# Convolution layers: gate products behind the a and b products, a fourth tap group on TensorE, weight parting on GpSimd

### Which function is being tuned?

```python
CONV_WIDTH_2 = 31
LN_EPS = 1e-5

def conv_branch(h, w_in, dw, db, ln_g, ln_b, w_out):
    a, b, gate = jnp.split(h @ w_in, 3, axis=-1)
    y = a * jax.nn.sigmoid(b)
    y = depthwise_conv(y, dw, db)
    y = jax.nn.silu(layernorm(y, ln_g, ln_b))
    return (y * jax.nn.silu(gate)) @ w_out
```

### What was edited?

- The loop makes the a and b products only; the eight gate products follow it. The order of the weight blocks follows.
- The taps of the last tile, the mean's product and the variance's product are placed behind gate products 0, 2 and in the middle of 5. The last gate product goes to the bank of the statistics.
- GpSimd sums the tiles of Z one by one (`gather`), so the mean takes one product; squares are summed on VectorE, so the variance takes one.
- Four tap groups (16 taps) on TensorE, 15 taps on VectorE. In the second layer VectorE works on 512 columns at once, with two running sums.
- GpSimd parts all weight blocks of these layers. Its program parts, gathers and builds diagonals in a fixed order.
- The block of the statistics is gone; the last gate is applied in the block of the output products, where ScalarE splits first and rounds the first two weight blocks behind.
- In the scan stage some waits between instructions of one engine go by the engine's own chain.

The diff, cut to its core:

```diff
-NGRP = 3
+NGRP = 4
...
-    tri = [("conv_w_in_2", 0, 8 * part + m) for m in range(8) for part in (0, 1, 2)]
-    stage("conv0", tri)
+    def conv_in(j):
+        return [("conv_w_in_2", j, 8 * part + m) for m in range(8) for part in (0, 1)] + [("conv_w_in_2", j, 16 + m) for m in range(8)]
+
+    stage("conv0", conv_in(0))
...
+                if behind is not None and behind[0] == k:
+                    behind[1](pe)
...
                 def _(a):
+                    if split and not splits_first:
+                        round_block(a, PSTART[stage] + 2)
                     if split:
+                        split[0](a, base_hi, base_low)
+                    if splits_first:
                         round_block(a, PSTART[stage] + 2)
-                        split[0](a, base_hi, base_low)
...
+            def gate_area(m):
+                return PS[:, (2, 0, 1)[m % 3] * 1024:(2, 0, 1)[m % 3] * 1024 + width] if m < DT - 1 else TAPS_PS
+
+            def gate(v, k):
+                v.wait_ge(silued, past + k + 1)
+                v.wait_ge(g_read, past + k + 1)
+                vtt(Z[:, k, 0:width], Z[:, k, 0:width], G[:, k, 0:width]).then_inc(gated_, 1)
+
+            def evict_gate(a, m):
+                a.wait_ge(blocks_done, first + 2 * DT + m + 1)
+                act(G[:, m, 0:width], gate_area(m), ACT.Silu).then_inc(g_read, 1)
+
+            def last_gate_and_high(a, base, base_low):
+                for k in range(DT):
+                    if k == 3:
+                        evict_gate(a, DT - 1)
+                    a.wait_ge(gated_, past + k + 1)
+                    act(Hh[:, k, 0:width], Z[:, k, 0:width], ACT.Copy).then_inc(split_hi, 1)
+
+            def last_gate_and_low(v, base, base_low):
+                for k in range(DT):
+                    if k == 4:
+                        gate(v, DT - 1)
+                    v.wait_ge(split_hi, base + k + 1)
+                    vtt(Hl[:, k, 0:width], Z[:, k, 0:width], Hh[:, k, 0:width].bitcast(F32), ALU.subtract).then_inc(split_low, 1)
...
                 def _(pe):
+                    def mean(pe):
+                        pe.wait_ge(z_gathered, (DT - 1) * (j_ + 1))
+                        product(TAPS_PS, C("ones"), ZACC, width, True, True).then_inc(z_summed, 1)
+
                     for m in range(DT):
-                        for part, read in enumerate((a_read, b_read, g_read)):
+                        for part, read in enumerate((a_read, b_read)):
                             if m >= 1:
                                 pe.wait_ge(read, past + m)
-                            if part == 2 and m == 0:
-                                mod_turn(pe, first_third, 7 * 512 + 256, MOD_ROWS)
                             tile_product(pe, PS[:, part * 1024:part * 1024 + width], width,
                                          fresh=input_fresh if m == 0 and part == 0 else None,
                                          mods=(6, (3, 5), 5 * 512) if m == 0 and part == 0 else (0, (), 0))
-                            if m >= 1 and part == 1:
-                                tensor_taps(pe, m - 1)
-                    tensor_taps(pe, DT - 1)
-                    pe.wait_ge(a_read, past + DT)
-                    for k in range(DT):
-                        pe.wait_ge(taps_added, past + k + 1)
-                        last = product(PS, C("ones"), Z[:, k, :], width, k == 0, k == DT - 1)
-                    last.then_inc(z_summed, 1)
+                        if m == 0:
+                            mod_turn(pe, first_third, 7 * 512 + 256, MOD_ROWS)
+                        else:
+                            tensor_taps(pe, m - 1)
+                    for m in range(DT):
+                        if m == 1:
+                            pe.wait_ge(a_read, past + DT)
+                        if m == 2:
+                            pe.wait_ge(b_read, past + DT)
+                        if 3 <= m < DT - 1:
+                            pe.wait_ge(g_read, past + m - 2)
+                        if m == DT - 1:
+                            pe.wait_ge(stats_made, 2 * j_ + 2)
+                        tile_product(pe, gate_area(m), width, behind=(3, S.total) if m == 5 else None)
+                        if m == 0:
+                            tensor_taps(pe, DT - 1)
+                        if m == 2:
+                            mean(pe)
...
+                    def gate_and_round(m):
+                        evict_gate(a, m)
+                        round_block(a, first + 2 * DT + m + 3)
+
                     input_scalar(a)
                     mod_copy(a, first_third, 5 * 512, MOD_ROWS)
                     for m in range(DT):
-                        base = PSTART[stage] + 3 * m + 1
-                        round_block(a, min(base + 1, PSTART[stage] + 3 * DT))
+                        round_block(a, first + 2 * m + 2)
                         if m >= 2:
                             a.wait_ge(s_free, 2 * past + nh * (m - 1))
-                        a.wait_ge(blocks_done, base)
+                        a.wait_ge(blocks_done, first + 2 * m + 1)
                         act(sa[:, m % 2, 0:width], PS[:, 0:width], ACT.Copy).then_inc(a_read, 1)
-                        round_block(a, min(base + 2, PSTART[stage] + 3 * DT))
-                        a.wait_ge(blocks_done, base + 1)
+                        round_block(a, first + 2 * m + 3)
+                        a.wait_ge(blocks_done, first + 2 * m + 2)
                         act(sb_[:, m % 2, 0:width], PS[:, 1024:1024 + width], ACT.Sigmoid).then_inc(b_read, 1)
-                        round_block(a, min(base + 3, PSTART[stage] + 3 * DT))
-                        a.wait_ge(blocks_done, base + 2)
-                        act(G[:, m, 0:width], PS[:, 2048:2048 + width], ACT.Silu).then_inc(g_read, 1)
-                    round_block(a, PSTART[stage] + 3 * DT + 2)
+                    round_block(a, first + 2 * DT + 2)
+                    for m in range(3):
+                        gate_and_round(m)
+                    a.wait_ge(z_summed, j_ + 1)
+                    act(ME[:, 0:width], TAPS_PS, ACT.Copy, scale=1.0 / D).then_inc(stats_made, 1)
+                    for m in range(4):
+                        S.square(a, m)
+                    gate_and_round(3)
+                    for m in range(4, DT):
+                        S.square(a, m)
+                    gate_and_round(4)
+                    a.wait_ge(sq_used, S.base + DT)
+                    alink(act(RST[:, 0:width], TAPS_PS, ACT.Ln, scale=1.0 / D, bias=EPSC[LN_EPS]))
+                    act(RST[:, 0:width], RST[:, 0:width], ACT.Exp, scale=-0.5).then_inc(stats_made, 1)
+                    for k in range(DT):
+                        a.wait_ge(z_scaled, past + k + 1)
+                        act(Z[:, k, 0:width], Z[:, k, 0:width], ACT.Silu, scale=V("conv_ln_g_2", past + k),
+                            bias=V("conv_ln_b_2", past + k)).then_inc(silued, 1)
+                        if k == 1:
+                            gate_and_round(5)
+                    gate_and_round(6)
...
+                    def gather(m):
+                        if m >= 1:
+                            g.wait_ge(taps_added, past + m + 1)
+                            if m >= 2:
+                                g.wait_ge(z_gathered, (DT - 1) * j_ + m - 1)
+                            nc.gpsimd.tensor_tensor(ZACC, Z[:, 0, 0:width] if m == 1 else ZACC, Z[:, m, 0:width], ALU.add).then_inc(z_gathered, 1)
+
+                    part_block(g, first + 2)
                     nc.gpsimd.memset(YP, 0.0).then_inc(padded, 1)
+                    build_diagonals(g, 0)
                     for m in range(DT):
-                        build_diagonals(g, m)
+                        part_block(g, first + 2 * m + 2)
+                        gather(m - 2)
+                        if m + 1 < DT:
+                            build_diagonals(g, m + 1)
+                        part_block(g, first + 2 * m + 3)
+                    gather(DT - 2)
+                    part_block(g, first + 2 * DT + 3)
+                    gather(DT - 1)
+                    part_block(g, first + 3 * DT + 1)
...
                     for m in range(DT):
-                        part_block_vector(v, PSTART[stage] + 3 * m + 2)
                         if m >= 1:
                             vector_taps(v, m - 1, 0)
-                        part_block_vector(v, PSTART[stage] + 3 * m + 3)
                         if m >= 1:
                             vector_taps(v, m - 1, 1)
-                        part_block_vector(v, PSTART[stage] + min(3 * m + 4, 3 * DT))
                         v.wait_ge(a_read, past + m + 1)
                         v.wait_ge(b_read, past + m + 1)
                         if m >= 2:
...
                             vector_taps(v, m - 1, 2)
                     for s in range(3):
                         vector_taps(v, DT - 1, s)
-                    part_block_vector(v, PSTART[stage] + 3 * DT + 2)
...
```

(105 more changed lines are left out.)

### What does the profiler show before the change?

The page is one execution under the profiler, slowest core; times in us unless marked ns, Lnnn a source line. Parts: engine busy times, 40 slices in busy tenths (PEclk is TensorE's granted clock), DMA queues, the critical chain, the costliest instruction groups (busy, mean ns, idle before and its releaser), DMA issues. The chain is left out here.

```text
span 2906.6 us, 66292 instructions
## 1 busy us (share of the span) xinstructions
PE 2582.3 (89%) x28644; PEld 1975.9 (68%) x28644; DVE 1550.6 (53%) x2689; ACT 1137.2 (39%) x1795; POOL 764.6 (26%) x436
## 2 busy tenths in 40 slices
PE   7998899979899996888888887979999999898987
PEld 5776587847578785777777775857788655576645
DVE  4634578883741313566666663334540366525995
ACT  4534332242453432454455443243422344423333
POOL 2413200002212125555445540122323200041201
PEclk9999899999789897899999998999999999998998
DMA  4224444333444442111111001542312100144431
GB/s 155 83 71 137 138 112 112 86 113 113 167 148 157 152 147 69 36 47 45 44 53 53 31 15 35 198 152 73 109 59 82 56 1 1 60 132 141 135 90 58
DMA packets 83661, 266.38 MB, mean 92 GB/s; under 512 B 11824, under 2 KB 12848, under 8 KB 82992
## 3 DMA queue, kind: packets, MB, share of 16 engines
q1 hardware_dynamic: 74160, 237.00, 25.4%
q10 hardware_dynamic: 9216, 25.17, 2.2%
HBM read 203.08 MB, written 36.70 MB: 82 GB/s over the span
## 5 line engine op out<-in xcount | busy, mean ns | idle before, releaser
L373 PE MATMUL ps<-h_parts_conv,w_parts_one 128*128 128x512 f32 x3168 | 581.3, 345 | 15.6 <-DVE h_parts_conv L359 13.8
L373 PEld LDWEIGHTS ps<-h_parts_conv,w_parts_one 128*128 128x128 f32 x3168 | 496.2, 191 | 104.8 <-DVE h_parts_conv L359 15.8
L373 PE MATMUL ps<-scratch_scan 64*64 64x64 f32 (+1 forms) x16704 | 382.8, 235 | 100.5 <-issue 58.4
L373 PEld LDWEIGHTS ps<-scratch_scan 64*64 64x64 f32 x16704 | 345.2, 137 | 145.0 <-issue 113.7
L441 POOL TENSOR_TENSOR w_parts_rwkv_out<-ring,w_parts_rwkv_out 128x1024 fp32r<-128x1024 f32 x78 | 186.4, 2391 | 785.7 <-ACT w_parts_rwkv_out L370 785.7
L441 POOL TENSOR_TENSOR w_parts_one<-ring,w_parts_one 128x1024 fp32r<-128x1024 f32 x82 | 202.6, 2473 | 684.9 <-ACT w_parts_one L370 684.7
L370 ACT ACTIVATE scratch_scan<-ps 128x384 f32<-128x384 f32 x560 | 239.4, 494 | 339.0 <-PE ps L373 182.9
L367 DVE SCALAR_TENSOR_TENSOR scratch_conv<-scratch_conv,vec 128x256 f32<-128x256 f32 (+1 forms) x656 | 332.5, 582 | 0.2
L373 PE MATMUL ps<-h_parts_attn,w_parts_rwkv_out 128*128 128x512 f32 (+1 forms) x1536 | 327.2, 372 | 1.1 <-DVE h_parts_attn L367 1.1
L373 PEld LDWEIGHTS ps<-h_parts_attn,w_parts_rwkv_out 128*128 128x128 f32 x1536 | 262.9, 188 | 58.7 <-issue 9.6
L370 ACT ACTIVATE w_parts_rwkv_out<-ring 128x1024 fp32r<-128x1024 f32 x104 | 109.6, 1057 | 366.1 <-PE ps L373 335.7
(11 more groups left out here) (218 smaller groups left out, 3317.7 us busy)
## 6 DMA issues: line engine op xcount, KB each, us to landing
ring<-in_weights SPq DMA_DIRECT2D x311, 512.0 KB, 3.8
rwkv_spill<-scratch_conv ACTq DMA_DIRECT2D x64, 384.0 KB, 2.3
stream<-rwkv_spill SPq DMA_DIRECT2D x64, 384.0 KB, 3.7
scratch_conv<-scratch_conv SPq DMA_DIRECT2D x128, 103.1 KB, 2.2
scratch_conv<-scratch_conv SPq DMA_DIRECT2D x128, 67.4 KB, 2.0
x_spill<-stream SPq DMA_DIRECT2D x2, 3072.0 KB, 11.5
y_spill<-scratch_scan SPq DMA_DIRECT2D x8, 384.0 KB, 2.6
scratch_rwkv_out<-y_spill SPq DMA_DIRECT2D x8, 384.0 KB, 6.2
```

What stands on the lines that cost most here:

```text
L373: return nc.tensor.matmul(o, l, r, start=start, stop=stop)
```

### How long did it take before?

| | |
|---|---|
| median of 3 | 2900.85 us |
| lowest, highest | 2898.05, 2907.89 us |
| the profiled execution | 2908.4 us, span 2906.6 us |
| mean granted clock of TensorE | 0.949 of full speed |
| TensorE busy (PE) | 2582.3 us (89%) |
| VectorE (DVE) | 1550.6 us (53%) |
| ScalarE (ACT) | 1137.2 us (39%) |
| GpSimd (POOL) | 764.6 us (26%) |

### What happened to the run time?

New time over old: 1.0135, so slower.

| | before | after |
|---|---|---|
| median | 2900.62 us (4 runs) | 2939.97 us (4 runs) |
| lowest, highest | 2898.05, 2907.89 us | 2937.14, 2948.26 us |
| span of the profiled execution | 2906.6 us | 2938.1 us |
| mean granted clock of TensorE | 0.949 | 0.942 |
| VectorE busy | 1550.6 us | 1515.4 us |

The changed kernel takes 1.0135 of the time before, 95% interval [1.0112, 1.0158]: 39 us slower. The profiled execution of the kernel before was a long one: it took 2908.4 us, 7.8 us above its median, while the profiled execution of the changed kernel took 2939.9 us, its median. The two spans therefore differ by less than the medians.

What follows compares the result with a forecast made beforehand. TensorE was taken as full in both convolution loops. Layer ends (-46 us), the fourth tap group (+18) and twelve stalls at 5.6 us (+67) took 2901 to 2940 us, shaded to 2935, range 2898 to 2962.

Steps and rivals of the forecast that it cites:

- The stall's length: Both layers' loops: before a(m+1) TensorE idles for a build (about 1.3 us) plus a parting (2.39 us), with signals 3.9 us.
- The slow clock behind a stall: Work on TensorE after each of twelve stalls: a stall costs 1.7 us more, 5.6 us with its idle time.
- The fourth tap group: TensorE in both layers, eight tiles each: an added third of 4.08 and 2.79 us, 11 + 7 us.
- The ends of the layers: Ends of both layers: fewer statistics products, with seven gate products under the statistics, give back 24 and 22 us.
- The parting off VectorE: Both layers' loops: removing weight parting from VectorE is off the path, since TensorE is full there; no gain counted.
- The forecast's other terms: Everything except the stalls: layer ends give back 46 us, the fourth tap group adds 18, net 28 us faster.
- The sum: Whole kernel: 2901 - 28 + 67 = 2940 us, shaded to 2935 us.

### Why was the prediction right, and where it was off?

The main cause of the 39 us is GpSimd's program order together with a two-deep buffer. In the loop GpSimd builds the diagonals of tile m+1 and only then parts the weights of a(m+1). The build overwrites what the taps of m-1 read, so it waits for them, and these taps are the last work of TensorE before a(m+1). TensorE therefore stood idle for a build and a parting in twelve of the sixteen tiles of the two layers, 6 x 3.89 us and 6 x 3.79 us, and worked at a lower clock behind eleven of the twelve stalls. With the parting put first the kernel took 2892.3 us, 0.996 of the time before [0.9944, 0.9976], where the changed kernel takes 1.0135 [1.0112, 1.0158]: 51 us less by that one exchange of two statements. With a third buffer of diagonals and the order unchanged it took 2896.6 us, 0.9973 [0.9963, 0.9984], 47 us less. The two take away different halves of the cause and agree.

Point by point:

- **The stall's length.** 3.9 us were forecast, from a build of 1.3 us and a parting of 2.39 us. It was 3.89 and 3.79 us. The build took 1.05 us and the parting some 2.5 us (two in a row took 5.02 us); the rest, 0.3 us in the first layer, is the handing over between the engines. The build was put too long by 0.25 us, the parting and the hand-over a little too short, and the errors made up for each other.
- **The slow clock behind a stall.** 1.7 us each were forecast, from one wait of the kernel before. The surplus was 11.2 + 8.9 = 20.1 us, 1.7 us each in the mean; the granted clock behind a stall was 0.66, then 0.84, then full. The page "TensorE: Matmul & The Clock Gate" of the Trainium skill, section "What's actually happening", names two clocks, 1.2 GHz when idle and 2.4 GHz when busy; the rows agree, as mixes of the two. Stalls and slow clock together made 66.1 us, against 67 in the sum. That the mean was hit is luck in part: single stalls of 3.8 to 3.9 us cost from nothing to 2.7 us of slow products, and in the trace of the kernel with three tap groups those of the second layer cost 2.6 us each.
- **The fourth tap group.** 11 + 7 us on TensorE were forecast, and 10.3 + 6.9 us are in the trace. As a price of the change this step failed: with three groups again, and all else changed, the kernel took 1.0138 [1.0118, 1.0158], as long as with four. In the first layer the stalls grew by 3.8 us, up to 5.41 us each, and two new ones made 4.6 us, most likely because the four taps that return to VectorE hold GpSimd up. In the second layer the stalls stayed as they were, but the products behind them took 6.7 us more, at a granted clock of 0.50 behind one of them; the reason for that is open.
- **The ends of the layers.** 24 and 22 us were forecast to come back. The traces leave 19.2 us for the first; the 27.0 us of the second hold 2.45 us from its loop, and 4.0 us of new waits for the tap stack in that loop stand against them, which the forecast did not have. In the first layer 9.48 us are a wait for a modulation block: it needs the ring slot of the second output weight block, which ScalarE rounds only behind eight splits. With that rounding first, the wait was 2.53 us. In time the gain could not be resolved (1.0132 [1.011, 1.0153]).
- **The parting off VectorE.** The forecast took TensorE as full in both loops and put this at nothing, from a row of the first layer. In the second layer of the kernel before that was wrong: VectorE was busy for 19.5 to 19.9 of 20 us, and TensorE waited for its parting four times, 2.45 us in all. One of these waits, and 20 us around it (busy of PE, PEld, DVE, ACT, POOL, then the clock):

```profile
2747.90 5.75 PE L373 MATMUL ps<-h_parts_conv,w_parts_rwkv_out 128*128 128x512 f32 x24 [0.98 <-DVE w_parts_rwkv_out L359]
...
2740.00:2760.00 20.00, 19.02 (x95) 13.52 (x94) 19.54 (x43) 7.21 (x8) 3.96 (x2) 1.00 0.47 136
```

- **What is left without the stalls.** The forecast's other terms promise 28 us less than the kernel before; the repaired kernels gain 0.4 and 0.3%, 12 and 8 us. With the parting put first, VectorE was busy for 19.8 to 19.9 of 20 us in the second layer's loop, though it had lost the parting and four of its taps, and TensorE waited 11.1 us there for tap stacks, and 8.0 instead of 3.1 us at the end of the first layer. VectorE's 512-wide taps took 1216 ns beside GpSimd's work, against 739 ns in a stretch without it; that the difference is waiting for GpSimd is inferred.
- **The sum.** It stood at 2940 us and was shaded to 2935; the median is 2940.0 us. The two layers together lost 41 us by the traces, where the sum had 39 (67 - 28). The ends and the new waits together gave back 3.8 us less than forecast, and the tap group and the stalls cost 1.7 us less. That the last digits agree is luck in part. The traces also differ by 10 us in the other direction in the stages between the layers. The profiled execution of the kernel before was itself 7.8 us above its median, and the edit of the scan, alone, gave 0.9995 [0.9985, 1.0005], so much of this is variation between executions.

### What carries over to other kernels?

When work goes to an engine that runs in order, read what it waits for in front of each piece, and when TensorE reaches the same points: a cheap helper (a 1 us build) placed ahead of an urgent piece (a 2.4 us parting) hands its own wait on to it. Put the urgent piece first or give the helper one more buffer; either one was worth 47 to 51 us here. And price a short stall with the slow products behind it: 3.8 us of idleness cost 5.5 us in the mean. Check each stage by rows of its own before calling an engine off its path: in the kernel before, VectorE had some room in the first loop (up to 18.6 of 20 us busy) and hardly any in the second (19.5 of 20).

### What did the runs show of the hardware?

VectorE and GpSimd hold each other up, in both directions. A `TENSOR_SCALAR` of 128x512 on VectorE took 541 ns in the kernel before. In the second loop of the changed one, where it meets GpSimd's parting, its like took 2.4 us (groups of VectorE, before and after, busy and mean ns of one):

```profile
L364 DVE TENSOR_SCALAR scratch_conv<-scratch_conv,vec 128x512 f32<-128x512 f32 x5 | 2.7, 541 | 0.0
...
L365 DVE TENSOR_SCALAR scratch_conv<-scratch_conv,vec 128x512 f32<-128x512 f32 x4 | 9.8, 2444 | 0.1
```

In the other direction, a parting of 2.4 us took 12.11 us beside an unbroken run of taps on VectorE in the first layer; GpSimd's and then VectorE's timeline of the changed kernel:

```profile
581.21 12.11 POOL L443 TENSOR_TENSOR w_parts_one<-ring,w_parts_one 128x1024 fp32r<-128x1024 f32 x1 [4.87 <-ACT w_parts_one L372]
...
574.01 17.04 DVE L369 SCALAR_TENSOR_TENSOR scratch_conv<-scratch_conv,vec 128x512 f32<-128x512 f32 x28
```

The page "SBUF — State Buffer" of the Trainium skill, section "Who interferes with whom", says that a VectorE instruction contends with GpSimd when it runs in a 2-port mode, which `tensor_scalar` can enter, or when it has two SBUF inputs and GpSimd's instruction reads SBUF; whoever issues first has the shared pair of ports for the whole instruction. The 2.4 us of the `TENSOR_SCALAR`, which has one tensor as input and started just behind a parting, are the length of one parting and agree with it. The taps are of the second kind. The 12.11 us are longer than any one instruction of VectorE in that stretch, and the parting ended 2.3 us after the last tap, as if it had done its work only then; the trace does not show why GpSimd did not get its turn between two taps. In the second layer, where the taps are all 512 wide, a parting beside them took 2.4 to 2.8 us.
